# Moving the reciprocal of a layer norm from a full row into two columns per partition, with smaller first loads and a few reordered steps

### Which function is being tuned?

```python
def layer_norm(x, g, b):
    xf = x.astype(jnp.float32)
    mu = jnp.mean(xf, -1, keepdims=True)
    var = jnp.mean(jnp.square(xf - mu), -1, keepdims=True)
    return ((xf - mu) * lax.rsqrt(var + LN_EPS)).astype(x.dtype) * g + b

...
    for l in range(DEPTH):
        ada = c_act @ w_ada[l] + b_ada[l]
        sh1, sc1, gt1, sh2, sc2, gt2 = [t[:, None, :] for t in jnp.split(ada, 6, axis=-1)]
        u = x * (1.0 + sc1) + sh1
        y = mixer(u, cos, sin, w_in[l], w_attn_br[l], conv_dw_w[l], conv_dw_b[l],
                  conv_ln_g[l], conv_ln_b[l], w_conv_pw[l], w_out[l])
        x = layer_norm(DN_ALPHA * x + (1.0 + gt1) * y, ln_mix_g[l], ln_mix_b[l])
        u = x * (1.0 + sc2) + sh2
        h = jnp.square(jax.nn.relu(u @ w_up[l])) @ w_down[l]
        x = layer_norm(DN_ALPHA * x + (1.0 + gt2) * h, ln_ffn_g[l], ln_ffn_b[l])
    return x
```

### What was edited?

In the layer norms the statistics are now also taken as columns: with a tile of x (or of its squares) as the stationary operand and one column of ones as the moving one, the sums of 128 tokens come out as one column, two columns for the 256 tokens. Variance, root and reciprocal work on 128 by 2 elements; two matmuls, with a broadcast column stationary and the identity moving, spread the reciprocal back into a 128 by 256 tile in PSUM, from which `dve_mod` (or the last gain) reads it; ScalarE copies it to SBUF for later use. The row sum of x stays beside its column sum, the centring reads it from PSUM, and the copy `late_row` is gone. A third pair is centred before `dve_mod`. The first loads of x and of chunk 0 are in quarters. In the even mixer the steps "z" and "gk" stand one chunk apart, in the odd mixer `head_weights` stands between the halves of a chunk, and the two sines of the rope table are computed together in an earlier step.

```diff
--- before.py
+++ after.py
@@ -204,8 +204,8 @@
     xx = sb("xx", [P, KT, 2, T], F32R)
     xh, xl = xx[:, :, 0, :], xx[:, :, 1, :]
     root = sb("root", [P, T])
-    dsq = sb("dsq", [P, T])
-    late_row = sb("late_row", [P, T])
+    dsq = sb("dsq", [P, TB])
+    col = sb("col", [P, 3, TB])
     rstd = sb("rstd", [P, T])
     ident = sb("ident", [P, P])
     ones = sb("ones", [P, P])
@@ -334,7 +334,8 @@
     psum = ctx.enter_context(nc.psum_tensor("bank", [P, 8, 512], F32))
     bank = [psum[:, i, :] for i in range(8)]
     STAT = 6
-    LATE, SQUARES = bank[7][:, 0:T], bank[STAT][:, T:2 * T]
+    RSTD, LATE = bank[STAT][:, T:2 * T], bank[7][:, 0:T]
+    LATE_COLS, SQUARE_COLS = bank[4][:, 0:TB], bank[STAT][:, TB:2 * TB]
     QUAD = (0, 1, 4, 5)
 
 
@@ -342,10 +343,10 @@
     hi_made = signal("hi_made")
     lo_made = signal("lo_made")
     chunk_used = signal("chunk_used")
-    x_loaded = [signal(f"x_loaded{q}") for q in range(2)]
+    x_loaded = [signal(f"x_loaded{q}") for q in range(4)]
     vec_loaded = signal("vec_loaded")
     rows_loaded = signal("rows_loaded")
-    first_loaded = [signal(f"first_loaded{q}") for q in range(2)]
+    first_loaded = [signal(f"first_loaded{q}") for q in range(4)]
     first_hi = signal("first_hi")
     first_lo = signal("first_lo")
     first_sq = signal("first_sq")
@@ -362,11 +363,13 @@
     six_folded = signal("six_folded")
     early_mean = signal("early_mean")
     late_sum = signal("late_sum")
-    late_copied = signal("late_copied")
+    late_cols = signal("late_cols")
     vec_scaled = signal("vec_scaled")
     late_moved = signal("late_moved")
     dsq_made = signal("dsq_made")
     var_made = signal("var_made")
+    inv_made = signal("inv_made")
+    spread = signal("spread")
     rstd_made = signal("rstd_made")
     xn_made = signal("xn_made")
     xh_made = signal("xh_made")
@@ -477,8 +480,8 @@
                 g.plan(s, n)
             xstage = s
         if kind == "ln":
-            for g, n in ((four_folded, 1), (six_folded, 1), (early_sum, 1), (early_mean, 1), (late_sum, 1), (late_copied, 1), (late_moved, 1), (stat_made, 1), (dsq_made, 1), (var_made, 1), (root_made, 1),
-                         (cen_made, 3 + 4), (sq_made, 5), (rstd_made, 1), (ln_made, KT),
+            for g, n in ((four_folded, 1), (six_folded, 1), (early_sum, 1), (early_mean, 1), (late_sum, 1), (late_cols, 1), (late_moved, 1), (stat_made, 1), (dsq_made, 1), (var_made, 1), (root_made, 1),
+                         (inv_made, 1), (spread, 1), (cen_made, 3 + 4), (sq_made, 5), (rstd_made, int(s != STAGES[-1][1])), (ln_made, KT),
                          (x_ready, KT)):
                 g.plan(s, n)
             xstage = s
@@ -530,7 +533,7 @@
     G_DVE = {n: i + 1 for i, n in enumerate(["glow", "fz", "zabs", "fabs", "gk", "fsum", "decayed", "A", "state", "oinv", "o"])}
 
     SMALL = {"ffn0": (1, 4, 40), "ffn2": (2, 5, HD + 8)}
-    EVEN = [0, "small", 1, "z", "gk", 2, "G", "decay", 3, 4, 5, "kt", 6, "A", 7, "kv", 8, "o", 9, "norm", 10, "spread"]
+    EVEN = [0, "small", 1, "z", 2, "gk", 3, "G", "decay", 4, 5, "kt", 6, "A", 7, "kv", 8, "o", 9, "norm", 10, "spread"]
     E_K, E_Q, E_V, E_G, F_Q, F_K, F_V = 0, 1, 2, 4, 6, 8, 10
 
     def heads(name, first=0, last=8):
@@ -659,9 +662,9 @@
     @block.sync
     def _(sp):
         sp.dma_start(vecT[:, 0, :], A["vectors"][:, 0, :]).then_inc(vec_loaded.sem, 16)
-        for q in range(2):
-            sp.dma_start(x[:, 4 * q:4 * q + 4, :], A["x"][:, 4 * q:4 * q + 4, :]).then_inc(x_loaded[q].sem, 16)
-            sp.dma_start(raw[:, 0, half_chunk(q)], A["chunks"][0, :, half_chunk(q)]).then_inc(first_loaded[q].sem, 16)
+        for q in range(4):
+            sp.dma_start(x[:, 2 * q:2 * q + 2, :], A["x"][:, 2 * q:2 * q + 2, :]).then_inc(x_loaded[q].sem, 16)
+            sp.dma_start(raw[:, 0, quarter(q)], A["chunks"][0, :, quarter(q)]).then_inc(first_loaded[q].sem, 16)
 
         def sp_small():
 
@@ -1343,8 +1346,8 @@
             pe_first_two(s, c0, moving)
             small()
             half_chunk(2, 0)
+            head_weights()
             half_chunk(2, 1)
-            head_weights()
             index(0)
             cnorm()
             index(4)
@@ -1459,24 +1462,34 @@
 
         def pe_ln(s):
 
-            def total(at, src, k, start, stop):
-                return pe.matmul(at, ones[:, :], src[:, k, :], start=start, stop=stop)
+            def columns(at, src, k, start, stop):
+                for b in range(TB):
+                    last = pe.matmul(at[:, b:b + 1], src[:, k, b * P:(b + 1) * P], ones[:, 0:1], start=(start and b == 0), stop=stop,
+                                     skip_group_check=True)
+                return last
 
             pe.wait_ge(x_ready.sem, xr(s, 6))
-            total(LATE, x, 6, True, False)
+            pe.matmul(LATE, ones[:, :], x[:, 6, :], start=True, stop=False)
+            columns(LATE_COLS, x, 6, True, False)
             pe.wait_ge(sq_made.sem, sq_made.at(s, 4))
-            total(SQUARES, xn, 6, True, False)
-            pe.wait_ge(x_ready.sem, xr(s, 7))
-            total(LATE, x, 7, False, True).then_inc(late_sum.sem, 1)
+            columns(SQUARE_COLS, xn, 6, True, False)
             if s[3] == "a":
                 for k in (4, 5):
-                    total(SQUARES, xn, k, False, False)
+                    columns(SQUARE_COLS, xn, k, False, False)
+            pe.wait_ge(x_ready.sem, xr(s, 7))
+            pe.matmul(LATE, ones[:, :], x[:, 7, :], start=False, stop=True).then_inc(late_sum.sem, 1)
+            columns(LATE_COLS, x, 7, False, True).then_inc(late_cols.sem, 1)
             pe.wait_ge(six_folded.sem, six_folded.at(s))
-            total(SQUARES, sixq, 0, False, False)
+            columns(SQUARE_COLS, sixq, 0, False, False)
             pe.wait_ge(sq_made.sem, sq_made.at(s, 5))
-            total(SQUARES, xn, 7, False, True).then_inc(stat_made.sem, 1)
+            columns(SQUARE_COLS, xn, 7, False, True).then_inc(stat_made.sem, 1)
+            keep_clock(6)
+            pe.wait_ge(inv_made.sem, inv_made.at(s))
+            for b in range(TB):
+                last = pe.matmul(RSTD[:, b * P:(b + 1) * P], col[:, 2, b:b + 1].broadcast_to((P, P)), ident[:, :], start=True, stop=True)
+            last.then_inc(spread.sem, 1)
             if s != STAGES[-1][1]:
-                keep_clock(18)
+                keep_clock(7)
 
         pe_setup()
         moving = None
@@ -1514,7 +1527,7 @@
 
             for k in tiles:
                 if s == "rms0":
-                    act.wait_ge(x_loaded[k // 4].sem, 16)
+                    act.wait_ge(x_loaded[k // 2].sem, 16)
                 else:
                     act.wait_ge(x_ready.sem, xr(s, k))
                 act.activation(xn[:, k, :], x[:, k, :], ACT.Square).then_inc(sq_made.sem, 1)
@@ -1552,7 +1565,7 @@
             for q in range(4):
                 for k in (2 * q, 2 * q + 1):
                     act_split("rms0", k)
-                act.wait_ge(first_loaded[q // 2].sem, 16)
+                act.wait_ge(first_loaded[q].sem, 16)
                 last = act.activation(wh[:, 0, quarter(q)], raw[:, 0, quarter(q)], ACT.Copy)
                 last.then_inc(first_hi.sem, 1)
             act_squares("rms0", range(4, KT))
@@ -1635,8 +1648,8 @@
                 if KIND[s] == "sq" and (g, j) == (3, 1):
                     for q in range(3):
                         act_square(NEXT[s], q)
-                if s == "ffn1" and (g, j) in ((1, 0), (2, 0)):
-                    act_rope(*((sinT, 1) if g == 1 else (cosT, 3)))
+                if s == "ffn1" and (g, j) == (0, 1):
+                    act_rope()
                 if s in SMALL and (g, j) == (0, 1):
                     _, parts, n = SMALL[s]
                     act.wait_ge(wsm_loaded.sem, 16 * parts)
@@ -1835,10 +1848,10 @@
             act_pairs(s)
             act_out(s, c0 + 7)
 
-        def act_rope(dst, at):
-
-            act.wait_ge(rope_made.sem, at)
-            act.activation(dst, red, ACT.Sin).then_inc(rope_made.sem, 1)
+        def act_rope():
+            for dst, at in ((sinT, 1), (cosT, 3)):
+                act.wait_ge(rope_made.sem, at)
+                act.activation(dst, red, ACT.Sin).then_inc(rope_made.sem, 1)
 
         def act_mod(s, before):
 
@@ -1847,6 +1860,8 @@
             for k in range(KT):
                 act.wait_ge(xn_made.sem, xn_made.at(s, k + 1))
                 act.activation(xh[:, k, :], xn[:, k, :], ACT.Identity, bias=fold[:, i, 1, k:k + 1]).then_inc(xh_made.sem, 1)
+            if KIND[before] == "ln":
+                act.activation(rstd[:, :], RSTD, ACT.Copy).then_inc(rstd_made.sem, 1)
             hi(base[s] + 2)
 
         def act_ln_bias(s):
@@ -1952,11 +1967,10 @@
             for k in (6, 7):
                 act.wait_ge(x_ready.sem, xr(s, k))
                 act.activation(xn[:, k, :], x[:, k, :], ACT.Square).then_inc(sq_made.sem, 1)
-            act.wait_ge(late_sum.sem, late_sum.at(s))
```

(37 more changed lines are left out.)

### What did one profiled run look like?

One profiled execution on the slowest core, in us unless ns is written; L12 is line 12 of the kernel. 1 busy time (PEld: TensorE's weight loads), 2 busy tenths in 40 slices (PEclk: granted clock), 3 DMA queues, 4 the chain that ended last, 5 costly groups with the idle time before them and its releaser, 6 DMA issues.

```text
span 1756.8 us, 26583 instructions
## 1 busy us (share of the span) xinstructions
PE 1720.4 (98%) x11172; PEld 1544.1 (88%) x11172; DVE 1382.3 (79%) x1851; ACT 919.3 (52%) x1138; POOL 291.5 (17%) x219
## 2 busy tenths in 40 slices
PE   9999999999999999999999998999999999999997
PEld 8888998988888888889888898898888998988886
DVE  7997665798789887787998779878755799888654
ACT  6554555655455554566554445746533546555433
POOL 1000000410110001050000159400001099000000
PEclk9999999999999999999999999999999999999999
DMA  8667541667676666426676544344555443344552
GB/s 300 260 258 267 183 168 73 223 237 264 245 267 261 263 229 261 181 97 226 234 263 263 212 170 144 123 166 168 192 186 176 144 167 130 135 151 185 192 192 72
DMA packets 53238, 348.13 MB, mean 198 GB/s; under 512 B 6769, under 2 KB 10370, under 8 KB 13186
## 3 DMA queue, kind: packets, MB, share of 16 engines
q1 hardware_dynamic: 53122, 346.46, 54.0%
HBM read 345.39 MB, written 1.05 MB: 197 GB/s over the span
## 4 chain that ended last, share of the span: by engine, by line
PE 87%; DVE 10%; ACT 2%; DMA 1%; issue 0%; SPq 0%; ACTq 0%; DVEq 0%
PE bank L949 41%; PE bank L948 21%; PE bank L901 7%; PE bank L902 6%; PE bank L903 6%; DVE wl L1988 3%; DVE bank L2486 2%; DVE arena L2533 1%; DVE arena L2505 1%; ACT wh L1511 1%; DMA raw<-in_chunks 1%; PE bank L930 1%; DVE arena L2504 0%; PE bank L1463 0%; DVE x L2619 0%; PE bank L1289 0%
## 5 line engine op out<-in xcount | busy, mean ns | idle before, releaser
L1988 DVE TENSOR_TENSOR wl<-raw,wh 128x2048 fp32r<-128x2048 f32 (+1 forms) x277 | 635.0, 2293 | 214.4 <-ACT wh L1511 213.7
L949 PE MATMUL bank<-xx,wh 128*128 128x512 f32 x1920 | 670.8, 394 | 0.0
L1511 ACT ACTIVATE wh<-raw 128x2048 fp32r<-128x2048 f32 (+1 forms) x277 | 522.3, 1886 | 261.0 <-DMA raw<-in_chunks 260.8
L948 PE MATMUL bank<-xx,wl 128*128 128x256 f32 x1920 | 540.3, 281 | 3.8 <-DVE xx L2430 2.8
L949 PEld LDWEIGHTS bank<-xx,wh 128*128 128x128 f32 x1920 | 359.7, 187 | 81.4
L949 PE MATMUL bank<-hx,wh 128*128 128x512 f32 x1216 | 425.0, 394 | 0.0
L948 PEld LDWEIGHTS bank<-xx,wl 128*128 128x128 f32 x1920 | 362.7, 189 | 7.0 <-DVE xx L2430 2.9
L948 PE MATMUL bank<-hx,wl 128*128 128x256 f32 x1216 | 341.3, 281 | 0.0
L901 PE MATMUL bank<-xx,wh 128*128 128x256 f32 x1008 | 291.1, 289 | 3.7 <-DVE xx L2430 2.4
L902 PE MATMUL bank<-xx,wh 128*128 128x256 f32 x1008 | 285.0, 283 | 0.0
L903 PE MATMUL bank<-xx,wl 128*128 128x256 f32 x1008 | 284.9, 283 | 0.0
(11 more groups left out here) (339 smaller groups left out, 1898.8 us busy)
## 6 DMA issues: line engine op xcount, KB each, us to landing
raw<-in_chunks SPq DMA_DIRECT2D x262, 1024.0 KB, 4.8
arena<-in_ada SPq DMA_DIRECT2D x48, 1024.0 KB, 7.0
raw<-in_chunks SPq DMA_DIRECT2D x16, 768.0 KB, 4.3
arena<-in_bias_rows SPq DMA_DIRECT2D x1, 2048.0 KB, 13.3
x<-in_x SPq DMA_DIRECT2D x2, 512.0 KB, 5.6
raw<-in_chunks SPq DMA_DIRECT2D x2, 512.0 KB, 6.9
arena<-in_w_uk SPq DMA_DIRECT2D x1, 1024.0 KB, 4.8
arena<-in_w_uv SPq DMA_DIRECT2D x1, 1024.0 KB, 9.0
```

Source lines behind the costliest of these rows:

```text
L948: pe.matmul(o[:, 0:T], lo_w, halves[:, 0, :], start=start, stop=False, skip_group_check=True)
L949: return pe.matmul(o.rearrange("p (h t) -> p h t", h=2), hi_w, halves, start=False, stop=stop, skip_group_check=True)
L1511: act.activation(wh[:, c % RING, at], raw[:, c % RING, at], ACT.Copy).then_inc(hi_made.sem, 1)
L1988: dve.tensor_tensor(wl[:, c % RING, at], raw[:, c % RING, at], wh[:, c % RING, at].bitcast(F32), ALU.subtract).then_inc(lo_made.sem, 1)
```

### How fast was the old version?

| | before |
|---|---|
| median of 3 runs | 1759.08 us (1758.52 to 1760.3) |
| profiled execution, its own time | 1758.52 us |
| its span | 1756.8 us |
| PE busy | 1720.4 us (98%) |
| DVE busy | 1382.3 us (79%) |
| ACT busy | 919.3 us (52%) |
| granted TensorE clock, mean | 0.997 |
| PE waiting for DVE `xl` at the start of a stage that follows a layer norm or modulation (L2430) | 5.2 us in 10 waits |
| VectorE reciprocals of the layer norms (L2630) | 4 of 1754 ns |

### What happened to the run time?

Change in run time: +0.62%.

| | before | after |
|---|---|---|
| median | 1759.07 us (4 runs, 1758.52 to 1760.3) | 1770.22 us (4 runs, 1769.32 to 1771.22) |
| profiled execution, its span | 1756.8 us | 1770.9 us |
| PE busy | 1720.4 us | 1732.9 us |
| DVE busy | 1382.3 us | 1378.2 us |
| granted clock, mean | 0.997 | 0.993 |

The ratio is 1.0062 with a 95% interval of 1.0045 to 1.008: the change makes the kernel slower by 11 us here. All runs compared here are fast ones.

The account below looks back on a forecast made before the run. TensorE was taken to bound the kernel (98% busy). Norms -4.6 us, start -0.8 and moved steps 0 to -0.3 summed to -5.5 us, 1753.6 us; the stated forecast was 1753.8 us, range 1751.0 to 1757.0.

Parts of the forecast that it names:

- Three moved steps: Reordered mixer steps and paired sines: said to stand where TensorE hardly waits, worth 0 to -0.3 us.
- the strongest way to the other side: ScalarE idle between the sines, or earlier head weights delaying TensorE, some 4 us each; norms giving nothing: 1763 us; slower 0.05.
- The layer norms: Four norms: -1.0 us for each of two after mixers, -1.4 inner after a feed-forward, -1.2 last; -4.6 us.
- The reciprocal of 0.15 us: Layer norms: on two columns the reciprocal should take some 0.16 us instead of 1.75.
- the 0.43 us of columns a tile: Layer-norm statistics: a tile costs 0.43 us as columns, the same as a row.
- the statistics that take 0.9 us longer after a mixer: Norms after a mixer: the extra column sum of x delays the statistics by about 0.86 us.
- the spread runs under the next centring: Layer norms: the two spread matmuls, about 0.5 us with drain, overlap the next centring, which sets the pace.
- The start: First microseconds: loading in quarters lets the first real matmul begin before 9.26 us; counted as -0.8 us.
- The bound of 0.97 us: Start: unchanged filler ends at 8.29 us, first real matmul at 9.26, so quarters give at most 0.97 us.

### Why was the prediction wrong?

The forecast was 1753.8 us, faster; the kernel took 1770.2 us, and 1767.0 us when measured again later, beside 1758.8 us for the kernel before.

**Main cause.** Three moved steps, which the prediction put at 0 to -0.3 us, cost most: with them put back the changed kernel took 1760.1 us against 1767.0 us for the whole change on the same chip. In the means that is 7.3 us (4.9 to 9.8 as 95% interval) of the 8.1 us that the whole change costs there. The step that failed is the sentence that they stand where TensorE hardly waits. That TensorE did not wait there was true of the old order and said nothing of the new one: what counted was where the steps put the work of ScalarE and VectorE that TensorE needs. The second trace of the whole change has new waits of 2.5, 1.5 and 0.8 us at the three places; in the ten runs of each kernel the mean granted clock was 0.9926 with the moved steps and 0.9944 without, which is another 3.2 us of 1760.

- "z" and "gk", the two steps that make the gates of the even mixer, one chunk apart: 3.7 us alone (ratio 1.0022, 1.0008 to 1.0036). ScalarE takes its work in program order, so the gates, whose input is there at 217.1 us, stand behind a wait of 5.8 us for the next chunk and its conversion; TensorE waits 2.5 us for them, against 0.2 before.
- The two sines together: 2.3 us alone in the mean, which is within noise (ratio 1.001, 0.9991 to 1.0029). GpSimd makes the second argument in the tile that the first sine reads, so ScalarE waits 10.5 us and weight chunks come late; TensorE waits 1.5 to 2.8 us, with a fall of the clock behind it in two of three traces. The prediction did name this as the strongest way to the other side, with 4 us, and ended it at 1763 us; it overlooked "z" and "gk" altogether.
- The head weights between the halves of a chunk: a wait of 0.8 to 0.9 us in both traces, where the prediction's way to the other side had some 4 us; not run alone.

**The layer norms.** Predicted -4.6 us. The critical stretches did shorten, where the clock stayed up: by 0.7 us for each of the two norms behind a mixer (forecast 1.0), by 1.3 for the inner one behind a feed-forward (1.4) and by 1.6 for the last (1.2), 4.2 us in all. The reciprocal of 0.15 us, the 0.43 us of columns a tile and the statistics that take 0.9 us longer after a mixer were right. That the spread runs under the next centring was not: the reciprocal waits 0.4 us for the filler ahead of the spread, and VectorE then stands idle for 0.54 us. At the third norm the next stage's first matmul comes 7.79 us after the first one of the statistics, against 7.82 before; the 0.7 us are gained behind it, where VectorE has one centring less among its steps.

Yet the norms alone gained nothing: ratio 1.0 (0.9982 to 1.0019). Two costs were not in the sum. The smaller tiles moved the feed-forward's hidden tiles in SBUF, and the down projections of the first block ran at 351.1 ns a pair instead of 348.9, 2.3 us in all with those of the second; with the freed space held by an unused tile they ran at 348.9 again. And a fall of the clock came behind 8 of 15 inner norms of the new form and behind none of 12 of the old one; a norm with such a fall takes 1.2 to 1.6 us longer than one without. Behind a mixer it came in all seven cases in which the clock had also fallen in that mixer, some 100 us before, and in none of the three others. Which part of the new form causes it (less filler, the column matmuls) was not isolated, and that these two costs together are all of the missing gain is an estimate: 2.3 us, and 8/15 of three norms at 1.4 us, 2.2 us. The granted clock of the timed runs agrees with the second: its mean was 0.9927 with the norms alone and 0.9940 in the kernel before beside them, 2.3 us of 1760, and 0.9930 against 0.9946 with the unused tile, 2.8 us, each with a standard error of some 1.2 us; this mean counts the idle end of a run too.

**The start.** Predicted -0.8 us. The first matmul does come 1 to 1.5 us earlier. The bound of 0.97 us was not one: it took the filler to end at 8.29 us, as in the one trace of the kernel before, and in the four traces with quarters it ends at 7.02 to 8.00. But a second wait was missed: the last quarter arrives late and TensorE waits 1.5 to 2.4 us for it, in every trace with quarters. With the quarters alone the kernel took +1.1 us in the mean (ratio 1.0004, 0.9992 to 1.0015), so neither a gain nor a loss is shown in time.

**What the clock took.** In the first trace of the change TensorE had 20.5 us at half clock against 3.4 before, and half of the difference, 8.5 us, is the largest single term of the 14.1 us by which the spans differ; the waits of the moved steps give 6.0 us more (2.3 + 2.8 + 0.9) and the slower down projections 2.3, against 4.2 from the norms. With 1.4 us net for the start (the last quarter's first matmul at 14.93 instead of 13.55 us) that makes 14.0. That it comes so near is in part luck. The clock's term is an upper bound, as TensorE was idle in a little of that time, and the pace differs between traces for no cause that they show: between 56 and 187 us (of the kernel before) the changed kernel falls 1.8 us further behind, with neither a wait nor half clock, and between 317 and 447 us it wins back 2.1. Part of the 8.5 is the moved steps' (the stretch behind the sines), part chance: stretches at 216 us also come in traces with the old order. The Trainium skill, "TensorE: Matmul & The Clock Gate", section "What's actually happening", says that activity releases the throttle and that the engine is throttled by default; the trace agrees where half clock follows the waits of 2.1 and 2.8 us. The prediction had no term for the clock, and its range of 6 us was narrower than the scatter of single runs, 1755.9 to 1765.6 us for the kernel before, measured beside the 1767.0 us.

### What carries over to other kernels?

Before a step is moved, follow the engine that is not the bottleneck through its own program: list what it must wait for ahead of the step and what stands behind it, as a 10 us wait on ScalarE became 1.5 to 2.8 us on TensorE two chunks later. Price a wait of some 2 us on a warm TensorE with the clock that may fall behind it. And after a change of tile sizes compare the medians of unchanged matmuls: here an address that moved cost 2.3 us, against 4.2 us that the norms gained, and one unused tile tells.

### What did the runs show of the hardware?

- The same matmuls with the moving tile at an address 1984 bytes lower in each partition take a median of 396 ns instead of 392. Why, the runs do not say.
- Seven waits of 2.1 to 2.8 us that the change or its parts added to TensorE were followed by half clock in five cases; of three added waits of 1.5 to 1.7 us none was.
- Filler that keeps the clock up can do harm where it stands ahead of real work: six filler matmuls before the spread take 1.58 us at full clock and 2.91 us when the clock has fallen, and a result that is ready waits 0.4 us for them to end in the one case and 1.7 us in the other.
- Loads cut in four start the work earlier and do not finish it earlier: first matmul at 7.75 to 8.22 us instead of 9.25 to 10.28, the last quarter's at 14.45 to 15.20 instead of 13.53 to 14.55 (and 15.48 in one trace with half clock).
